# Regrouping the modulation steps of a fused two-block kernel: four at each of four places, eight instead of sixteen inside attention

**Profiler page.** One profiled execution on the slowest core, in us unless ns is written; L12 is line 12 of the kernel. 1 busy time (PEld: TensorE's weight loads), 2 busy tenths in 40 slices (PEclk: granted clock), 3 DMA queues, 4 the chain that ended last, 5 costly groups with the idle time before them and its releaser, 6 DMA issues.

```text
span 2937.4 us, 29652 instructions
## 1 busy us (share of the span) xinstructions
PE 2630.1 (90%) x9800; PEld 1749.3 (60%) x9800; DVE 1469.8 (50%) x3150; ACT 905.0 (31%) x2248; POOL 992.2 (34%) x1040
## 2 busy tenths in 40 slices
PE   8899888987988888999888889798788999989999
PEld 6467744433434465678445555474365888857888
DVE  2531667798776425314777767777445100172000
ACT  2242244445543322321444444422333100123000
POOL 0000367676777600002576665666600000000000
PEclk9999999999999998999999999999996999979999
DMA  5455799999999953555999999999930344412444
GB/s 223 158 216 201 276 386 410 410 410 399 391 409 410 411 219 142 215 207 224 383 410 411 411 411 409 411 411 411 411 117 29 129 158 149 145 65 87 156 145 157
DMA packets 187296, 817.50 MB, mean 278 GB/s; under 512 B 20592, under 2 KB 22656, under 8 KB 154128
## 3 DMA queue, kind: packets, MB, share of 16 engines
q0 software_dynamic: 148784, 549.31, 47.1%
q1 hardware_dynamic: 38368, 266.35, 24.4%
HBM read 814.54 MB, written 1.05 MB: 278 GB/s over the span
## 4 chain that ended last, share of the span: by engine, by line
PE 52%; DMA 20%; POOL 11%; DVE 9%; issue 6%; ACT 2%; DVEq 0%; ACTq 0%; POOLq 0%; SPq 0%
PE work L603 45%; DMA arena<-experts_down,arena 13%; PE acc L603 6%; DMA arena<-experts_up,arena 6%; POOL arena L561 6%; POOL arena L586 6%; DVE arena L1648 3%; PE work L677 1%; DVE arena L1563 1%; DVE small L1494 1%; DVE arena L1494 0%; DVE mx L1506 0%; DVE arena L1505 0%; DMA ring<-stream 0%; DMA c<-consts 0%
## 5 line engine op out<-in xcount | busy, mean ns | idle before, releaser
L603 PE MATMUL acc<-arena 128*128 128x512 f32 x1860 | 893.6, 616 | 196.5 <-DMA arena<-experts_up,arena 160.9
L1648 DVE SCALAR_TENSOR_TENSOR arena<-arena,acc 128x1024 f32<-128x1024 f32 x512 | 620.3, 1220 | 364.6 <-DMA arena<-experts_down,arena 350.4
L586 POOL DMA_INDIRECT arena<-experts_down,arena x512 | 495.3, 967 | 887.3 <-DVE arena L1632 636.8
L603 PE MATMUL work<-arena,ring 128*128 128x256 f32 x3460 | 764.0, 383 | 24.3 <-ACT arena L1424 14.5
L603 PEld LDWEIGHTS acc<-arena 128*128 128x128 f32 x1860 | 340.7, 194 | 676.1 <-issue 579.6
L603 PEld LDWEIGHTS work<-arena,ring 128*128 128x128 f32 x3460 | 663.3, 192 | 129.4 <-issue 31.3
L561 POOL DMA_INDIRECT arena<-experts_up,arena x512 | 489.6, 956 | 235.1 <-issue 145.8
L603 PE MATMUL work<-h,ring 128*128 128x256 f32 x1440 | 332.1, 390 | 12.6 <-issue 10.6
L603 PEld LDWEIGHTS work<-h,ring 128*128 128x128 f32 x1440 | 276.9, 195 | 63.8 <-issue 23.1
L1223 ACT ACTIVATE arena<-arena 128x2 f32<-128x2 f32 x256 | 51.9, 203 | 634.0 <-DVE arena L1648 416.6
L603 PE MATMUL work<-lent,ring 128*128 128x256 f32 x992 | 224.2, 379 | 0.0
(11 more groups left out here) (234 smaller groups left out, 1682.4 us busy)
## 6 DMA issues: line engine op xcount, KB each, us to landing
ring<-stream SPq DMA_DIRECT2D x252, 1024.0 KB, 4.9
arena<-experts_down,arena POOLq DMA_INDIRECT x512, 15.6
arena<-experts_up,arena POOLq DMA_INDIRECT x512, 15.6
arena<-na_bias POOLq DMA_DIRECT2D x2, 2048.0 KB, 14.7
arena<-consts POOLq DMA_DIRECT2D x1, 2392.0 KB, 21.0
lent<-consts POOLq DMA_DIRECT2D x2, 1024.0 KB, 16.6
arena<-consts POOLq DMA_DIRECT2D x1, 1816.0 KB, 12.2
x<-x_in SPq DMA_DIRECT2D x1, 1024.0 KB, 5.5
```

Source lines behind the costliest of these rows:

```text
L586: pool.indirect_dma_start(down[:, (l * PICKS + n) % ROWS, :], None, experts[2 * l], bass.IndirectOffsetOnAxis(ap=expert[:, n:n + 1], axis=0))\
L603: ins = nc.tensor.matmul(o, w, r, start=start, stop=stop, **kw)
L1648: ins = v.scalar_tensor_tensor(row, row, 1.0, tok, ALU.mult, ALU.mult, accum_out=dot[:, n:n + 1])
```

**Timings so far.**

| | before |
|---|---|
| median of 3 runs | 2939.28 us (2938.03 to 2940.7) |
| profiled execution, its own time | 2939.28 us |
| its span in the trace | 2937.4 us |
| granted TensorE clock, mean | 0.961 of full speed |
| TensorE matmul busy | 2630.1 us (90%) |
| TensorE weight load busy | 1749.3 us (60%) |
| VectorE, ScalarE, GpSimd busy | 1469.8, 905.0, 992.2 us |
| chain of waits that ended last | PE 52%, DMA 20%, POOL 11%, DVE 9%, issue 6%, ACT 2% |
| ring loads | 252 of 1024.0 KB, median 4.9 us from issue to landing |
| ring loads issued in the first 30 us | 4.7 / 10.9 / 21.8 us to landing (min, median, max) |

**Task.**

```python
# first block, for each layer l
x = x + token_mixer(rms_norm(x, norm_mix[l]), w_in[l], ...)   # 8 neighbourhood + 8 windowed GQA heads, gates, w_out
x = x + peer_ffn(rms_norm(x, norm_ffn[l]), ...)               # 128 of 16384 expert rows a token

# second block, for each layer l
mod   = split(silu(c)     @ w_mod[l] + b_mod[l], 6)           # does not depend on x
mod_c = split(silu(c_ctx) @ w_mod[l] + b_mod[l], 6)
```

**Change tried.** A layer's 24 modulation steps stood as 1 beside the first norm, 2 ahead of attention, one in each of 16 attention units, 3 behind the branch products and 2 behind the output projection. Now they stand as 4, 4, one in every second unit (8), 4 and 4. The second group moves ahead of the rotation matmuls. Since round 0 is then complete before attention, its copy on ScalarE moves ahead of attention, and its transposition on TensorE from behind the first branch product to the end of attention. The host packs the tiles in the new order.

```diff
-MOD_NORM, MOD_HEADS, MOD_MERGE, MOD_FFN = 1, 2, 3, 2
-MOD_UNITS = range(N_GATE)
+MOD_NORM, MOD_HEADS, MOD_MERGE, MOD_FFN = 4, 4, 4, 4
+MOD_UNITS = range(0, N_GATE, 2)
...
                 read(KD)
+                mod_steps(MOD_HEADS)
                 for j in range(3):
                     w = 2 * T if j < 2 else T
                     b = bank(f"rot{l}", j)
                     pe.wait_ge(sem(f"qk_normed{l}"), 5 + j)
                     src = qk1[:, 8 + 2 * j:10 + 2 * j, :].rearrange("p a b -> p (a b)")
                     mm(b[:, 0:w], k1("rot1"), src[:, 0:w], inc=bank_full)
-                mod_steps(MOD_HEADS)
                 attention(f"att{l}", units1(l), prob, prob_t, (f"rotated{l}", 3, f"val{l}", TT),
                           f"gate{l}", mod_steps)
+                mod_turn(0)
 
                 copied(pe, f"att{l}O", 15)
...
-                    if j == 0:
-                        mod_turn(0)
                 mod_steps(MOD_MERGE)
...
+                mod_copy(0)
                 attention(f"att{l}", units1(l), prob, prob_t, f"gate{l}")
-                mod_copy(0)
                 mod_copy(1)
```

**Predicted.** TensorE was taken to bound both layers outside the expert rows. Norm, heads, merge and FFN costs, less 8 us of attention and 0.5 for the turn, gave +6.5 and +4.5, +11 in all: 2950 us, between 2943 and 2957.

**Effect.** Change in run time: +1.0%.

| | before | after |
|---|---|---|
| median of 4 runs | 2939.54 us (2938.03 to 2940.7) | 2969.48 us (2967.52 to 2970.8) |
| ratio | | 1.0102, 95% interval 1.0084 to 1.0119 |
| profiled execution, its own time | 2939.28 us | 2964.72 us |
| its span | 2937.4 us | 2962.8 us |
| mean granted TensorE clock | 0.961 | 0.956 |

The kernel became slower by 29.9 us. The profiled execution happened to be the quickest of the five of this kernel, so the trace accounts for 25.4 us.

What follows compares the result with a forecast made beforehand.

Steps and rivals of the forecast that it cites:

- The gain in attention: Attention, each layer: a modulation step costs TensorE 1.00 us, so eight steps fewer give back 8 us.
- The wait for the fourth step: All four places: the fourth step needs a reloaded slot, about 6.1 us from the start of a batch.
- The place behind the output projection: FFN place: the second sum of squares moves from 290.08 to about 295.3, +5 us a layer.
- The place behind the branches: Merge place: the fourth step, the turn and a block that lands behind another, +2 us a layer.
- The first step that failed: Modulation groups: delays summed from reload and step times, as heads +2, merge +2, FFN +5 us, without a slow-clock term.
- the group ahead of the rotation: Heads place: fourth step ends near 95.6, rotation matmul near 96.7, which VectorE wanted at 94.81: +2 us a layer.
- The second step that failed: Norm place: four steps delay the reloaded block the first projection needs, +6 us in layer 0, +4 in layer 1.
- The rival that the prediction named: Reloads land before needed: 16 us leave attention, some 8 come back elsewhere, kernel takes 2931 us; chance of faster 0.08.

**Why the prediction had the right direction and too small a size.**

The prediction was 2950 us, between 2943 and 2957. It forecast a slower kernel because of the ring, and missed the size: 29.9 us slower, not 11.

**The main cause.** Each modulation step reads 1 MB of weights in 1.0 us, and the ring that feeds TensorE holds four such blocks. Four steps in a row use up the ring, and the fourth has to wait until the slot of the block before the group is loaded again. In the trace of the changed kernel the waits of the modulation steps come to 28.7 us in nine pieces, eight of them ahead of a fourth step; before, the waits of TensorE for the ring were 5.7 us in two. With fixed constants in place of the modulation weights, so that no step reads the ring (the product is then left out), the same change made the kernel faster: 2922.01 us against 2931.66 us for the old order. With three steps in a group instead of four, and twelve instead of eight inside attention, the kernel took 2949.4 us instead of 2969.48.

**The gain in attention: right in layer 0, 1.8 us too large in layer 1.** The prediction took 8 us a layer for eight steps fewer. An attention unit without a step takes 6.30 us, one with a step 7.30, and the gain was 8.0 us in layer 0. In layer 1 it was 6.2 us, since attention started there in a slower stretch of the clock after than before (the first score matmuls took 2.08 us, before 1.14, and the first gate projection 5.72, before 4.86).

**The wait for the fourth step: right at six of eight places.** It was worked out as 6.1 us from the start of a group. The trace shows 6.0 to 6.2 us ahead of the rotation, behind the branches and behind the output projection, in both layers; beside the first norm it was 6.9 and 8.0 us. The place behind the output projection was forecast at +5 us; from the start of its group to the sum of squares it cost 5.1 and 5.2 us.

**The place behind the branches: near, and in part by luck.** It was forecast at +2 us, for the fourth step, a transposition, and a wait of the output projection for a block that lands behind another. It cost 2.7 and 2.6 us, but no such wait stands in the trace: the fourth step and the transposition ran at the slow clock, in 1.94 and 1.12 us instead of 1.06 and 0.66, and the block landed meanwhile. Where idle matmuls kept the clock up, the wait was there, with 1.88 and 0.93 us.

**The first step that failed: a wait was priced at its own length.** The sum took every matmul behind a wait at full speed. But after a still of 3.25 us behind the branches of layer 0 TensorE was granted 0.50 of its clock, and a step took 1.94 us instead of 1.06, and the projection of 128 records behind it 29.4 instead of 27.9. Of the eight fourth steps of the traced execution six were slow (1.73 to 1.94 us); the two behind the output projections were not (1.06 us). That also is why the group ahead of the rotation cost 3.3 and 3.5 us and not the 2 that were forecast. When TensorE repeated idle matmuls during the waits (on data that lies on the chip, with the result thrown away), that group cost 1.9 and 2.1 us, the fourth steps at all seven places so treated took 1.04 to 1.07 us, and the kernel took 2956.43 us, 13.1 us less. The gap between forecast and outcome is 19 us. In the traces the two layers cost 26.2 us more than before, 15.2 more than forecast, and the idle matmuls took back 8.5 of these, 1.2 of them by a reload that landed earlier. So by the traces the idle matmuls gave back about half of the gap, and by the medians two thirds. The share of the slow clock is not shown more exactly, since the group beside the first norm of layer 0 had no idle matmuls and they brought new waits behind the branches. "TensorE: Matmul & The Clock Gate" of the Trainium skill describes in its section "HAM oscillation — how this bites in real kernels" a matmul loop in which the wait for DMA behind each piece throttles the engine, so that the next piece starts slowly. The trace agrees for six of the eight waits, with 0.50 granted from 264 to 268 us, and not for the two behind the output projections, with 1.00 granted from 302 to 306 us.

**The second step that failed: the reloads beside the norm of layer 1 were taken at their undisturbed length.** The forecast there was +4 us, and +6 in layer 0; measured were 7.6 and 7.1. The reload for the fourth step took 10.8 us and the one for the projection 8.42, where 4.74 had been read from the trace before, because GpSimd starts the 2 MB load of the attention bias at the same moment. With that load held back they took 4.9 and 4.80 us. The first of them is issued about 2.8 us before the group begins, so it then landed in time. The place cost 3.6 us less in layer 1, which leaves +4.0, the size that was forecast, and +3.7 in layer 0; the kernel took 2961.28 us. "DMA: Bandwidth & Descriptors" of the Trainium skill, in "Queues, rings and completion order", has each DMA engine take turns between the queues it has work for. The trace agrees as far as the reload goes, with 8.42 us beside the bias load and 4.80 us without it.

**The rival that the prediction named** was that the reloads land before they are needed, for 2931 us. Its arithmetic of the order was near: with no ring the change gave 9.7 us, forecast 8. Its condition did not hold at any of the eight places.

**What stays open.** The gains of the single repairs do not simply add up: each wait removed moves others. Why the part behind the expert queries of layer 1 took 1.9 us less in the trace after is open, and none of these runs separates the share of the slower clock in the plain and in the profiled executions, which differ by about 5 us in the changed kernel. Why the kernel with the bias load held back has runs near 2955.6 and near 2961.8 us is open too.

**What to carry to other kernels.**

Before work is moved within a stream that comes through a fixed ring, count it in ring slots, not only in engine time: work that reads much and computes little belongs between pieces that read little, and never in runs as long as the ring is deep. A wait of some microseconds on TensorE can cost more than its length, since what follows it may run at half the clock (here behind six of eight waits, once for the next 4 us); price those microseconds at both speeds. And look at what else is loading at that moment.

**What the runs showed of the hardware that was not expected.**

The fall of the clock did not follow every wait of the same length. In the changed kernel the wait of 3.25 us behind the branches of layer 0 was followed by a step of 1.94 us, and the wait of 3.21 us behind the output projection by one of 1.06 us. With the bias load held back it was the other way round in layer 0: 1.07 us behind a wait of 3.32, and then 1.93 us behind a wait of 3.32. Whether one and the same kernel pays for a changing number of its waits from run to run is not shown, as each kernel has one trace. Its five times spread from 2964.7 to 2970.8 us, but those of the kernel before did so too, from 2936.8 to 2943.2 us in nine runs on another chip.

Keeping the engine busy with matmuls whose result is thrown away was worth 13.1 us here, although the fourth steps began no earlier at six of the seven places.
